# A hybrid decoder step: when the finished tile's output is gated inside the mixing loop

**Trace summary.** One profiled execution on the slowest core, in us unless ns is written; L12 is line 12 of the kernel. 1 busy time (PEld: TensorE's weight loads), 2 busy tenths in 40 slices (PEclk: granted clock), 3 DMA queues, 4 the chain that ended last, 5 costly groups with the idle time before them and its releaser, 6 DMA issues. The chain is left out here.

```text
span 1496.1 us, 24403 instructions
## 1 busy us (share of the span) xinstructions
PE 1319.2 (88%) x9660; PEld 920.9 (62%) x9660; DVE 621.4 (42%) x1050; ACT 377.0 (25%) x743; POOL 257.0 (17%) x299
## 2 busy tenths in 40 slices
PE   6999999954889898898988966899999999993987
PEld 4669999933567586685765834344544454442876
DVE  2324454047654655646656317021121111116464
ACT  2322232120424233243332311211111111113332
POOL 0000000021321232213322100112222222200110
PEclk9999999965989999999999977899999999996999
DMA  6211323066102112011120108669999999955451
GB/s 199 85 50 59 110 84 113 17 152 191 39 25 69 38 49 84 25 67 49 49 74 11 42 32 310 255 227 338 342 351 339 345 358 352 323 223 211 141 172 44
DMA packets 151338, 226.12 MB, mean 151 GB/s; under 512 B 12651, under 2 KB 123835, under 8 KB 146670
## 3 DMA queue, kind: packets, MB, share of 16 engines
q1 hardware_dynamic: 130606, 171.27, 34.2%
q10 hardware_dynamic: 11184, 28.48, 5.4%
q0 software_dynamic: 9504, 25.77, 4.4%
HBM read 183.37 MB, written 46.76 MB: 154 GB/s over the span
## 5 line engine op out<-in xcount | busy, mean ns | idle before, releaser
L1661 PE MATMUL psum<-experts 128*128 128x512 f32 x528 | 235.2, 599 | 2.6 <-DVE experts L1683 2.6
L627 PE MATMUL psum<-split_parts 128*128 128x344 f32 x1224 | 194.1, 321 | 0.0
L627 PEld LDWEIGHTS psum<-split_parts 128*128 128x128 f32 x1224 | 193.9, 188 | 0.1
L1661 PEld LDWEIGHTS psum<-experts 128*128 128x128 f32 x528 | 101.2, 192 | 130.5 <-issue 127.2
L1427 PE MATMUL psum<-decode_and_mix 64*64 64x64 f32 x3584 | 121.2, 221 | 10.1 <-ACT decode_and_mix L1322 5.4
L1698 DVE COPY experts<-psum 128x256 f32<-128x256 f32 x33 | 14.0, 425 | 275.0 <-PE psum L1668 275.0
L1401 PE MATMUL psum<-decode_and_mix 128*128 128x512 f32 x256 | 127.3, 655 | 0.7 <-ACT decode_and_mix L1283 0.7
L1427 PEld LDWEIGHTS psum<-decode_and_mix 64*64 64x64 f32 x3584 | 113.7, 136 | 16.8 <-issue 14.5
L1677 PE MATMUL psum<-experts 128*128 128x512 f32 x264 | 119.3, 594 | 1.5 <-ACTq L1714 1.0
L2264 PE MATMUL psum<-last_parts 128*128 128x512 f32 x432 | 101.1, 394 | 0.0
L1401 PEld LDWEIGHTS psum<-decode_and_mix 128*128 128x128 f32 x256 | 53.6, 216 | 63.6 <-issue 62.0
(11 more groups left out here) (371 smaller groups left out, 1715.7 us busy)
## 6 DMA issues: line engine op xcount, KB each, us to landing
experts<-in_w_gate SPq DMA_DIRECT2D x33, 1024.0 KB, 5.8
experts<-in_w_up SPq DMA_DIRECT2D x33, 1024.0 KB, 10.6
experts<-in_w_down SPq DMA_DIRECT2D x33, 1024.0 KB, 12.3
project<-in_w_in SPq DMA_DIRECT2D x18, 512.0 KB, 5.0
last<-ye_d SPq DMA_DIRECT2D x16, 512.0 KB, 6.9
conv_out_d<-project ACTq DMA_DIRECT2D x12, 512.0 KB, 3.1
decode_and_mix<-conv_out_d SPq DMA_DIRECT2D x8, 768.0 KB, 4.8
until_mixed<-in_x_prompt SPq DMA_DIRECT2D x8, 512.0 KB
```

The costliest lines, as they stand in the source:

```text
L627: mm = nc.tensor.matmul(thirds(u)[:, b], w[:, u, k, :], x[:, k, b * TB:(b + 1) * TB], start=(i == 0 and k == 0), stop=(i == 2 and k == KD ...
L1661: mm = nc.tensor.matmul(bank(2 + s.v), xgT[s.v][:, k, :], wgu[s.u][:, k, :], start=(k == 0), stop=(k == KD - 1))
```

**Old kernel.**

| what | value |
|---|---|
| median of 3 runs | 1496.92 us (1495.38 to 1507.93) |
| the profiled execution | 1497.95 us, of which the span of the records is 1496.1 us |
| PE busy | 1319.2 us (88% of the span) |
| DVE busy | 621.4 us (42%) |
| ACT busy | 377.0 us (25%) |
| POOL busy | 257.0 us (17%) |
| mixing loop, first record of PE to the last of DVE | 365.85 to 897.79 us |
| one turn of the loop (first transposes of og to the next turn's) | 507.80 to 569.27 us, 61.5 us |

**Task.**

```python
# head group A, per 128-query block
m  = max(max(s), sink);  p = exp(s - m) / (sum(exp(s - m)) + exp(sink - m));  o = p @ v
# head group B, chunked: A = strict(k k^T * decay) * beta, solved as (I + A)^-1
v_new = u - w @ S
o     = qg @ S + qk @ v_new
S     = S * gl + kd^T @ v_new
o     = rmsnorm(o, dn_norm) * silu(dz)          # norm and output gate
h     = h + concat(o_att, o_dn) @ w_out
```

**Patch.** Four moves, and no instruction is added or removed:

- POOL multiplies the gate of tile t-1 first in the turn, ahead of the mask and of both powers, so that `rms_pow("o")` follows directly on `rms_pow("qk")`.
- DVE runs `gated_out(t-1)` after the beta values and ahead of the couplings (L1198 to L1210), no longer behind them.
- DVE runs `largest(t, 0)` behind the couplings, no longer ahead of the beta values. This holds for tile 0 too.
- ACT runs `mix_rows(t-1)` ahead of `exponentials(t, 0)`, no longer between the two.

```diff
@@ gpsimd: tile
                 def tile(t, first=False):
+                    if not first:
+                        gate(t - 1)
                     g.wait_ge(S("v_D"), t + 1)
                     g.tensor_tensor(E_, E_, bm(cst[:, C_NEG:C_NEG + P], NH), ALU.add).then_inc(S("D"), 1)
                     rms_pow("qk", r16, m16, 16, t)
                     if not first:
-                        gate(t - 1)
                         rms_pow("o", r8, m8, NH, t - 1)
@@ vector: tile
                         state(t - 1)
                         gated(t - 1)
-                    largest(t, 0)
                     v.wait_ge(S("r_qk"), t + 1)
                     V.tensor_tensor(rk2, r16[:, NH:], r16[:, NH:], ALU.mult).then_inc(S("v_rk2"), 1)
                     V.tensor_tensor(kab, m16[:, NH:], r16[:, NH:], ALU.mult).then_inc(S("v_kab"), 1)
                     v.wait_ge(S("v_rk2"), t + 1)
                     V.tensor_tensor(bet, rk2, gb[:, t, 0:NH], ALU.mult).then_inc(S("v_bet"), 1)
+                    if not first:
+                        gated_out(t - 1)
                     v.wait_ge(S("v_bet"), t + 1)
@@ vector: tile, behind the couplings
                         V.tensor_tensor(MT[0][:, hs], bm(cst[:, C_EYE:C_EYE + HD], 4), Lo[0][:, hs], ALU.subtract).then_inc(S(f"MT{g}"), 1)
-                    if not first:
-                        gated_out(t - 1)
+                    largest(t, 0)
                     v.wait_ge(S("tokv_ps"), t + 1)
@@ scalar: tile
                     A.activation(kt, heads(bank(1)), ACT.Copy).then_inc(S("kt"), 1)
-                    exponentials(t, 0)
                     if not first:
                         mix_rows(t - 1)
+                    exponentials(t, 0)
                     exponentials(t, 1)
```

**Estimate beforehand.** PE was taken to be nearly always busy, its stall for og the gain left. Each turn saves 7.23 us (5.11 start, 2.12 clock); seven save 50.6, so 1497.95 becomes 1447 us, range 1443 to 1462.

**Outcome.** Change in run time: -3.4%.

The changed kernel takes 1449.08 us (median of 4 runs, 1446.05 to 1454.67) against 1500.4 us for the kernel before (4 runs, 1495.38 to 1507.93, the earlier three among them). The ratio is 0.966, with a 95% interval of 0.960 to 0.971. The profiled execution took 1448.9 us with a span of 1447.0, against 1497.95 and 1496.1: 49.1 us less span. The forecast was 1447 us, within 1443 to 1462.

A forecast was written before the change was run, and what follows sets the result against it.

The forecast's parts named there:

- The step: Mixing loop: PE's transposes of the gated output wait 5.03 us a turn for DVE's og, then restart slowly.
- the wait for the power: DVE at L1114, ahead of the gating: waits about 1.1 us for POOL's 8-column power, which gives r_o.
- The moved maximum: DVE's first maximum, behind the couplings: takes 1.75 us, between the ends 1.59 and 2.55.
- the likeliest case: Whole loop, all in time: 1447 us, own range 1445 to 1450; chance 0.62.
- DVE as the bound: Rival: late couplings or maximum delay QK and PE's L1485, 0.5 to 1.2 us a turn, 1451 to 1456; chance 0.20.
- The step that was feared for: DVE's L1205 in the couplings, held up by POOL's first L1050: about 2 us would show it.
- The clock stayed up: Against the rival that PE's 0.69 wait keeps the clock down: only 5.1 us a turn won, 1462; chance 0.10.
- "Slower": Rival: r_o late, from a late szst load at POOL's gate, delays DVE's later work; 1505 us; chance 0.04.

The follow-up runs named there:

- the useless matmuls: The kernel before with five extra matmuls, used by no output, where PE waits for og; 1483.05 us, ratio 0.989.
- the changed kernel with the held-back pair: The changed kernel with one matmul pair of the projection's first half held back until behind the transposes of og; 1449.91 us, ratio 0.965.

**Why the prediction was right.**

**The stall and its price.** The step held: PE stood for og and for nothing else. The gating alone shows it, since the place of og's steps was the only thing changed, and the useless matmuls split the price into the wait and the clock. A turn was to get shorter by 7.23 us and got shorter by 7.37 (61.47 less 54.10). The 0.14 more are two small terms: the second half of the projection starts 0.49 us behind the transposes of the values, where 0.59 was taken from tile 0, and lasts 7.02 to L1486, where 7.06 was taken.

**POOL and DVE.** og was put 1.41 us ahead of PE's need and came 1.41 ahead; the wait for the power was put at 1.1 and is 1.12; L1117, the old L1116 of 1.78 in the earlier trace rows, takes 0.69 with POOL idle. QK was put 0.3 ahead of PE and is 0.24 ahead; but the sum left out the 0.25 us from QK's end to PE's start, so the margin that it forecast wasn't there. That QK costs 0.06 us a turn and not a microsecond is in part luck. The moved maximum was put at 1.75 us; from L1146 to L1216 it takes 1.63, and its small step L1148 only 0.20.

**ACT.** No margin was forecast between the exponentials and the copies, and there is none: 507.98 and its 0.19, then 508.07. That the move on ACT is needed was forecast from the queue and shown by its undoing, 7.36 us a turn.

**What the prediction gave too much credit.** It followed the four moves as one chain and so didn't see that three of them buy no time. It had the numbers for it: og at 502.37 even with the slow L1116 was still in time, the same rows give about 502.5 for the gating alone (the expectation of that run), and with the maximum left ahead QK would have been earlier. The question "which of these moves would do alone" was not asked.

**The sum.** Seven turns at 7.37 are 51.6 us; 50.6 were forecast. The span fell by 49.1. The difference is in the first turn, which takes 58.00 us (498.48 less 440.48), 3.90 more than the others: the gap of 2.17 and, behind it, the clock at the lower level for the next matmuls, 3.54 us where they take 2.08 in a later turn. The first profile of before happened to have none. Two terms make up for part of it, 51.6 less 3.9 plus 1.4: the loop's first L1402 starts 0.62 us earlier, and behind the loop the clock falls one step later, so that the old L1377 takes 1.11 us and not 1.94. The first turn's term was in no rival. It is most of the 5 us of the likeliest case's own range, and between the two profiles of the kernel before it comes and goes. That the profiled time came out within 2 us of the forecast is thus in part luck: 3.9 us that were not in the sum stand against the 1.4 and the 1.0 by which the seven turns did better.

**The rivals.** DVE as the bound came about by 0.06 us a turn only, and by 1.25 when POOL's order is undone. The step that was feared for, the old L1205 beside POOL's first L1050, takes 0.69 us as before; it is POOL that takes 1.77. The clock stayed up through the one gap of 0.69, and behind the loop the same gaps of about 0.9 that go before the stretch of the earlier trace rows brought it down one step later than in the kernel before. "Slower" came about in one experiment, by another way than the one named: not r_o but ACT's queue.

**What to carry to other kernels.**

Where an engine that is nearly always busy has one wait that recurs, find what is made late for it and ask whether it is late for want of time or of order; here the maker idled 8 us behind it. Count the restart at the lower clock with the wait. Then try each move of a reordering alone: the margins it leaves (for og 0.18 and 1.41 us here, for QK none) decide what the next edit brings, and a move that brings no time may use them up.

**What the runs showed of the hardware.**

- **DVE and POOL hold each other up, both ways.** In the changed kernel the gate follows L1030 at once, and it is POOL that waits: 1.46 us and not 1.28, while DVE's L1237 keeps its 0.48. With POOL's order of before, an 8-column step of DVE takes 1.23 us and not 0.17, from 498.17 to the end of POOL's gate at 499.37. The Trainium skill (SBUF — State Buffer, section "SBUF: two separate sides") says that whichever of the two starts first keeps the shared pair for the whole instruction. These rows agree. Others do not: DVE's L1198, with both inputs in SBUF, takes 1.22 us at 499.99, begun inside POOL's power of 499.23 to 500.87, as long as the 1.23 that it takes in tile 0 with POOL idle; and the 8-column step that took 1.23 beside the gate takes 0.17 in the changed kernel, at 493.85, while POOL is in its powers (490.90 to 495.42). For powers, then, the rule doesn't hold here; the measurement decides.
- **A gap on the first pass of the loop.** PE stands with no releaser in the levels of tile 0 in all twelve profiles (1.4 to 2.1 us, once or twice), in those of the first turn in eleven (1.0 to 3.3 us, one to three times), and in no later turn. Whether instructions arrive late, or a large transfer is in their way, was not tried.
- **The same stall, different restarts.** With a stall of 7.36 us in each turn, L1476 to L1486 takes 8.85, 9.06 and 10.31 us in three turns running, against 7.51 at the upper clock: 1.3 to 2.8 us for the slow restart.
- **From DVE's end to PE's start.** Where PE waits for QK it starts 0.24 to 0.27 us behind QK's end (POOL's order of before, and the changed kernel with the held-back pair); for og it started 0.06 behind (507.74 to 507.80). Which part of the 0.25 is whose was not tried.
